# A decoder layer streamed from HBM: another order of the buffer slots, two more of them, and four small inputs made or fetched in another way

### What does this kernel compute?

```python
h = rms_norm(x, g_mix_pre)
c_q, c_kv, k_r, sq, sk, sv = split(h @ w_in)
out_a = mla_attention(...)                 # 8 heads, latents of 512, rotary by positions
out_b = swa_attention(..., sinks, rel_bias)  # 16 heads, window 128, T5 bias
mix = concatenate([out_a, out_b]) @ w_o
x = x + rms_norm(mix, g_mix_post)          # the residual needs x itself
h = rms_norm(x, g_ffn_pre)
ff = (silu(h @ w_gate) * (h @ w_up)) @ w_down
x = x + rms_norm(ff, g_ffn_post)
```

### Which lines change?

Slots are now listed in the order in which they open, so that a load goes to the next slot that will be free. The tiles `kt` and `qa` give two more slots, for one load each. Tiles move to make room, `own` becomes a ring of four. The bias is read in long rows: one run of 1984 floats for each query row, in place of 8 rows of 192. The residual is copied out of `x_raw` by ScalarE, chunk by chunk, instead of being read a second time; the matrix of ones is set by GpSimd; the positions come as one row and are spread over the partitions by a matmul. One load of the output projection goes ahead of the matmuls of the latent output.

```diff
+RUN = (S_HEADS // 2 - 1) * BAND + KEYS
+OPENED = {FIRST - 1: HIGH_SLOTS, N_UQ + 2: [S_KT], N_WO: [S_SP], N_WO + 1: [S_ONCE, S_QA], N_WO + 2: [S_SPT],
+          N_WO + 7: [S_ROWS, S_TURNED]}
 def places():
-    place = [n % RING for n in range(N_HIGH)]
-    after = HIGH_SLOTS + [(N_HIGH + i) % RING for i in range(RING)]
...
-    cycle = [RING, RING + 1] + ring[:BETWEEN] + list(range(RING + 2, RING + EXTRA)) + ring[BETWEEN:]
...
+    place, before = list(range(RING)), [None] * RING
+    for m in range(N_ALL - RING):
+        if place[m] not in ONCE:
+            place.append(place[m])
+            before.append(m)
+        place += OPENED.get(m, [])
+        before += [None] * len(OPENED.get(m, []))
+    return place[0:N_ALL], before[0:N_ALL]
...
             def load(n):
                 if BEFORE[n] is not None:
                     sync.wait_ge(used, BEFORE[n] + 1)
-                elif n in range(N_HIGH, N_HIGH + FREED):
+                elif PLACE[n] in HIGH_SLOTS:
                     sync.wait_ge(used, FIRST)
-                elif n == N_MORE:
+                elif PLACE[n] == S_SP:
                     sync.wait_ge(E["turned"], S_GROUPS)
-                elif n == N_MORE + 1:
+                elif PLACE[n] == S_KT:
+                    sync.wait_ge(E["s_scores"], S_GROUPS)
+                elif PLACE[n] in (S_ONCE, S_QA):
+                    sync.wait_ge(E["a_scores"], PAIRS)
+                elif PLACE[n] == S_SPT:
                     sync.wait_ge(E["s_valued"], S_GROUPS)
                     sync.wait_ge(E["peak"], S_GROUPS + PAIRS)
-                elif n == N_ONCE:
-                    sync.wait_ge(E["a_scores"], PAIRS)
-                elif n > N_MORE:
+                elif PLACE[n] in (S_ROWS, S_TURNED):
                     sync.wait_ge(E["oa_mm"], KL)
...
-                if k == 2:
-                    sync.dma_start(pos_i[:, :], positions.broadcast_to([P, S])).then_inc(pos_ready, 16)
...
+            nc.gpsimd.memset(ones, 1.0).then_inc(E["ones_laid"], 1)
...
+                if k >= OWNS:
+                    pool.wait_ge(used, first_no(k - OWNS) + 1)
+                nc.gpsimd.tensor_copy(own[:, k % OWNS, 0:T], f(x_hi[:, k, WINDOW:KEYS]))
...
+            act.dma_start(pos_i[:, :], positions).then_inc(pos_ready, 16)
...
+                copy(x_own[:, k, :], x_raw[:, k, WINDOW:KEYS]).then_inc(E["x_kept"], 1)
...
-                        act.dma_start(sp_[T * h:T * h + T, :, :],
-                                      bass.AP(tensor=band_row.tensor, offset=h * BAND,
-                                              ap=[[1, T], [2 * BAND, S_PAIRS], [1, KEYS]])).then_inc(bias_in, 16)
+                        act.dma_start(sp_flat[T * h:T * h + T, 0:RUN],
+                                      bass.AP(tensor=band_row.tensor, offset=h * S_PAIRS * BAND,
+                                              ap=[[1, T], [1, RUN]])).then_inc(bias_in, 16)
...
-            act.dma_start(x_own[:, :, :], x_own_in).then_inc(own_in, 16)
...
+                    mm(bank[7][:, :], ones_row[:, :], pos_f[:, :], True, True).then_inc(E["pos_spread"], 1)
...
             w_o(6)
+            w_o(7)
...
-            w_o(7)
```

More of the change, by code:

```diff
@@ L83 @@
 EXTRA = 4
-N_MORE = N_WO + 15
-BETWEEN = 6
-N_ONCE = N_MORE + 2
 HIS = 3
+OWNS = 4
 FREED = HIS + 2
 HIGH_SLOTS = [RING + EXTRA + 1 + i for i in range(FREED)]
-N_HIGH = FIRST + RING
+S_SP, S_SPT, S_ROWS, S_TURNED, S_ONCE = range(RING, RING + EXTRA + 1)
+S_KT, S_QA = HIGH_SLOTS[-1] + 1, HIGH_SLOTS[-1] + 2
+ONCE = (S_ONCE, S_KT, S_QA)
+OPENED = {FIRST - 1: HIGH_SLOTS, N_UQ + 2: [S_KT], N_WO: [S_SP], N_WO + 1: [S_ONCE, S_QA], N_WO + 2: [S_SPT],
+          N_WO + 7: [S_ROWS, S_TURNED]}
 X_SEMS = 4
@@ L124, in places @@
 def places():
-    place = [n % RING for n in range(N_HIGH)]
-    after = HIGH_SLOTS + [(N_HIGH + i) % RING for i in range(RING)]
-    place += [after[i % len(after)] for i in range(N_MORE - N_HIGH)]
-    ring = [after[(N_MORE - N_HIGH + i) % len(after)] for i in range(len(after))]
-    cycle = [RING, RING + 1] + ring[:BETWEEN] + list(range(RING + 2, RING + EXTRA)) + ring[BETWEEN:]
[L131 to L137, removed]
+    place, before = list(range(RING)), [None] * RING
[6 more added lines that the diff above has]
+    return place[0:N_ALL], before[0:N_ALL]
 PLACE, BEFORE = places()
@@ L188, in fixed_matrices @@
     return np.concatenate([np.eye(P, dtype=np.float32), np.tile(eye, (2, 2)), np.tile(rot, (2, 2)),
-                           np.kron(np.eye(2, dtype=np.float32), rot), np.ones((P, P), np.float32),
+                           np.kron(np.eye(2, dtype=np.float32), rot),
                            np.tile(eye[::-1], (2, 1))], axis=1)
@@ L205, in visible, with build @@
     return np.tile(m, (2, 1))
-def build(nc, x_t, x_own_in, gain_in_two, positions, small_in, matrices_in, mask_in, buckets, rel_bias, w_first, w_stream, out):
+def build(nc, x_t, gain_in_two, positions, small_in, matrices_in, mask_in, buckets, rel_bias, w_first, w_stream, out):
     ctx = ExitStack()
@@ L231, in build @@
         spots = ([8 * i for i in range(RING)] + [A + kb for kb in (72, 64, 0, 16, 40)]
-                 + [HI0 + 8 * i for i in range(HIS)] + [A + 8, A + 24])
+                 + [HI0 + 8 * i for i in range(HIS)] + [A + 8, A + 24, A + 56, A + 48])
         raw = [sb(f"raw{i}", kb, [P, 2048]) for i, kb in enumerate(spots)]
@@ L238, in build @@
         C = A + 80
-        own = sb("own", C, [P, KD, 2 * T], F32R)
+        own = sb("own", C + 4, [P, OWNS, 2 * T], F32R)
         own_x = sb("own_x", C + 8, [P, KD, T])
-        qn = sb("qn", C, [P, PAIRS, 2, T])
-        x_own = sb("x_own", C + 8, [P, KD, T])
+        qn = sb("qn", C + 4, [P, PAIRS, 2, T])
+        x_own = sb("x_own", C, [P, KD, T])
         cos_t = sb("cos_t", C + 12, [P, S])
@@ L248, in build @@
         skv_own = sb("skv_own", C + 17, [T, 256])
-        matrices = sb("matrices", C + 18, [P, 5 * P + T])
-        ident, stacked, rot_stacked, rot, ones = (matrices[:, P * i:P * i + P] for i in range(5))
+        SHIPPED = 4 * P + T
+        matrices = sb("matrices", C + 18, [P, SHIPPED + P])
+        ident, stacked, rot_stacked, rot = (matrices[:, P * i:P * i + P] for i in range(4))
+        ones = matrices[:, SHIPPED:SHIPPED + P]
         fold_m = stacked[:, 0:T]
-        fold_back = matrices[:, 5 * P:5 * P + T]
+        fold_back = matrices[:, 4 * P:SHIPPED]
         small = sb("small", C + 21, [P, SMALL])
@@ L279, in build @@
         band = sb("band", A + 69.5, [S_HEADS, BAND])
-        pos_i = sb("pos_i", A + 71, [P, S], I32)
+        pos_i = sb("pos_i", A + 71, [1, S], I32)
+        pos_f = sb("pos_f", A + 77, [1, S])
+        ones_row = sb("ones_row", A + 79, [1, P])
         ang, kk, kh = (sb(n, A + 73 + 2 * i, [P, S]) for i, n in enumerate(("ang", "kk", "kh")))
         mask = sb("mask", A + 70, [P, S])
-        sp_ = sb("sp", A + 72, [P, S_PAIRS, KEYS])
+        sp_flat = sb("sp", A + 72, [P, S_PAIRS * BAND])
+        sp_ = sp_flat[:, :].rearrange("p (s n) -> p s n", s=S_PAIRS)[:, :, 0:KEYS]
         c_rows = sb("c_rows", A, [P, KT, LORA])
@@ L310, in build @@
         qa = sb("qa", A + 48, [P, KL, HEADS, T])
-        oa = sb("oa", A + 48, [P, KL, HEADS, T])
-        probs = sb("probs", C, [P, PAIRS, S])
+        oa = sb("oa", C + 4, [P, KL, HEADS, T])
+        probs = sb("probs", C + 4, [P, PAIRS, S])
         qa_rows = [sb(f"qa_rows{i}", C + 12 + 2 * i, [P, LORA]) for i in range(2)]
@@ L315, in build @@
         junk = sb("junk", A + 42, [P, LORA])
[L318 to L322, removed]
+        o_rows = [sb(f"o_rows{i}", C + 4 + 2 * i, [P, 512]) for i in range(2)]
+        mg = sb("mg", C + 8, [P, KD, T])
+        m_sq = sb("m_sq", A + 36, [P, KD, T])
+        x1_g = sb("x1_g", C + 4, [P, KD, T])
+        x1 = sb("x1", C, [P, KD, T])
         n_m, n_root, n_y, n_a, r_post, r_ffn = (sb(n, A + 62 + 0.25 * i, [P, T]) for i, n in enumerate(
@@ L337, in build @@
         band_row = nc.dram_tensor("band_row", (S_HEADS, BAND), F32, kind="Internal").ap()
-        w_in = [sem(f"w_in{i}") for i in range(RING + EXTRA + 1 + FREED)]
+        w_in = [sem(f"w_in{i}") for i in range(S_QA + 1)]
         tail_in, gain_in = sem("tail_in"), sem("gain_in")
@@ L344, in build @@
             sem(n) for n in ("small_ready", "matrices_ready", "mask_ready", "pos_ready", "rel_ready"))
-        band_moved, bias_in, own_in, y_out = (sem(n) for n in ("band_moved", "bias_in", "own_in", "y_out"))
+        band_moved, bias_in, y_out = (sem(n) for n in ("band_moved", "bias_in", "y_out"))
         w_hi, w_lo, used = sem("w_hi"), sem("w_lo"), sem("used")
@@ L358, in build @@
         E = {name: sem(name) for name in " ".join((
-            "x_taken x_low own_ready x_summed ones_made band_mm band_made angle_made sines",
-            "cos_made own_in_turn",
+            "x_taken x_low own_ready x_kept x_summed ones_made band_mm band_made angle_made sines",
+            "cos_made own_in_turn ones_laid pos_made pos_spread pos_taken",
```

(40 more changed lines are left out.)

### What did one profiled run look like?

The page is one execution under the profiler, slowest core; times in us unless marked ns, Lnnn a source line. Parts: engine busy times, 40 slices in busy tenths (PEclk is TensorE's granted clock), DMA queues, the critical chain, the costliest instruction groups (busy, mean ns, idle before and its releaser), DMA issues.

```text
span 581.8 us, 6145 instructions; the slowest of 8 cores (576.3 to 581.8 us)
## 1 busy us (share of the span) xinstructions
PE 473.7 (81%) x2612; PEld 239.4 (41%) x2612; DVE 109.5 (19%) x214; ACT 102.8 (18%) x211; POOL 60.7 (10%) x76
## 2 busy tenths in 40 slices
PE   3999999999999979999986766767767668666664
PEld 3777764454444534444431321312224435333332
DVE  4599815144400041000000000000000000000001
ACT  5546523353212210101110000010000010000000
POOL 2466801111000030000000000000000000000000
PEclk9999999999999979999999999999999999999999
DMA  7999999999699999999999999999999999999994
GB/s 189 335 317 326 309 311 337 342 344 344 225 309 337 342 350 344 342 310 339 348 343 346 347 311 339 353 343 346 348 307 341 346 348 344 345 311 346 346 346 161
DMA packets 31020, 189.36 MB, mean 325 GB/s; under 512 B 3549, under 2 KB 4622, under 8 KB 9744
## 3 DMA queue, kind: packets, MB, share of 16 engines
q1 hardware_dynamic: 29324, 187.06, 95.4%
q10 hardware_dynamic: 1668, 1.90, 1.4%
HBM read 188.40 MB, written 0.54 MB: 325 GB/s over the span
## 4 chain that ended last, share of the span: by engine, by line
DMA 52%; PE 39%; DVE 5%; ACT 1%; issue 1%; POOL 0%; DVEq 0%; SPq 0%
DMA raw<-w_stream 52%; PE bank L390 38%; DVE ang L809 1%; DMA raw<-w_first 1%; DVE low L817 1%; DVE x_lo L809 1%; PE bank L1251 0%; PE bank L1298 0%; PE bank L1168 0%; ACT sp L638 0%; DVE kk L809 0%; POOL sp L501 0%; DVE kk L834 0%; ACT sq L534 0%; DVE own_x L850 0%
## 5 line engine op out<-in xcount | busy, mean ns | idle before, releaser
L390 PE MATMUL bank<-raw,x_g 128*64 128x512 f32 x704 | 165.2, 607 | 47.4 <-DMA raw<-w_stream 43.2
L390 PE MATMUL bank<-raw,hid 128*64 128x256 f32 x704 | 85.4, 385 | 43.4 <-DMA raw<-w_stream 43.3
L390 PEld LDWEIGHTS bank<-raw,x_g 128*64 128x64 f32 x704 | 47.3, 138 | 155.5 <-issue 93.4
L390 PEld LDWEIGHTS bank<-raw,hid 128*64 128x64 f32 x704 | 49.2, 136 | 78.5 <-DMA raw<-w_stream 42.6
L1057 DVE TENSOR_TENSOR gu<-bank,r_ffn 128x512 f32<-128x512 f32 x11 | 7.6, 692 | 216.7 <-PE bank L390 216.7
L390 PE MATMUL bank<-high,x_hi 128*128 128x512 f32 (+1 forms) x80 | 31.1, 389 | 9.9 <-DVE low L817 9.9
L508 POOL TENSOR_TENSOR hid<-gu,act_h 128x256 f32<-128x256 f32 x11 | 8.0, 727 | 229.8 <-ACT act_h L755 229.8
L390 PE MATMUL bank<-low,x_hi 128*128 128x512 f32 (+1 forms) x80 | 30.5, 382 | 0.0
L390 PE MATMUL bank<-high,x_lo 128*128 128x512 f32 (+1 forms) x80 | 30.4, 380 | 0.0
L390 PE MATMUL bank<-raw,mix 128*64 128x512 f32 x128 | 29.7, 600 | 0.5 <-ACT mix L534 0.5
L534 ACT ACTIVATE g_rows<-bank 128x512 f32<-128x512 f32 x11 | 6.6, 597 | 108.5 <-PE bank L390 108.5
(11 more groups left out here) (210 smaller groups left out, 431.1 us busy)
## 6 DMA issues: line engine op xcount, KB each, us to landing
raw<-w_stream SPq DMA_DIRECT2D x166, 1024.0 KB, 32.8
raw<-w_first SPq DMA_DIRECT2D x16, 416.0 KB, 13.5
x_raw<-x_t SPq DMA_DIRECT2D x16, 256.0 KB, 12.8
raw<-w_stream SPq DMA_DIRECT2D x2, 512.0 KB, 31.2
sp<-band_row ACTq DMA_DIRECT2D x2, 384.0 KB, 26.6
x_own<-x_own ACTq DMA_DIRECT2D x1, 512.0 KB, 6.4
matrices<-matrices SPq DMA_DIRECT2D x1, 352.0 KB, 14.1
pos_i<-positions SPq DMA_DIRECT2D x1, 256.0 KB, 10.8
```

The source lines that it names most:

```text
L390: return nc.tensor.matmul(out_, lhs, rhs, start=first, stop=last)
```

### How long did it take before?

| what | before |
|---|---|
| profiled execution; its span on the slowest core | 583.6 us; 581.8 us |
| moved by DMA, mean rate | 189.36 MB, 325 GB/s |
| rate in 180 to 200 us; in 300 to 400 us | 347 GB/s; 341 GB/s |
| TensorE busy in 100 us from 200; from 300 | 95.31 us; 70.30 us |
| chain that ended last | DMA 52%, PE 39%, DVE 5% |
| queue 10 (ScalarE's): packets, MB, share of 16 engines | 1668, 1.90, 1.4% |
| `pos_i`, one transfer; `matrices`, one transfer | 256.0 KB; 352.0 KB |

### What did the forecast say?

The prediction took DMA's loads to set the end: 583.9 us less 5.5 for the hole, 1.8 for bytes and 0.7 for long rows gave 575.9 us. It stated 576.3 us, range 573.5 to 580.5.

### What happened to the run time?

Change in run time: -1.4%.

The kernel after takes 575.63 us (median of four runs, 575.22 to 576.62). Against the runs of the kernel before, the ratio is 0.9861, with a 95% interval of 0.9843 to 0.9880: 8.1 us of 583.9, between 7.0 and 9.2. Runs that took some per cent longer, with cores at a lower granted clock, are left out unless they are named; here that is one of the kernel before, at 605.99 us. The profiled execution took 576.62 us; its slowest core has a span of 574.8 us.

What follows compares the result with a forecast made beforehand.

Steps and rivals of the forecast that it cites:

- the sum: Whole kernel: 583.9 - 5.5 - 1.8 - 0.7 = 575.9 us, stated as 576.3 us.
- The bound: From 300 us on: loads set the end; TensorE works 70 of 100 us, DMA is full at 341 GB/s.
- The hole's cause: SyncE's queue stands 20.5 us until about 140 us and 13.4 us until about 153.6 us; DMA drains, slots 31 to 33 free.
- The hole's price: DMA idle around 148 us: 5.6 us in four windows; closing it should gain about 5.5 us.
- The step that doesn't stand by itself: Whole kernel: whatever shortens DMA's work or fills its hole moves the end, so 5.5, 1.8 and 0.7 us add.
- the last two terms: DMA transfers: fewer bytes, net 1.8 us; long bias rows on queue 10, perhaps 0.7 us.
- The two new slots: First stage: load 48 goes into `kt` at about 120 us; six loads of 3 us each then lie behind 148 us.
- The savings: Transfers: x's second read 1.5 us, positions 0.8, ones 0.2, bias 0.7 more, net 1.8; long rows 0.7; together 2.5 us.
- The added work: Early on ScalarE, DVE and TensorE: a few microseconds beside a full DMA, off the path.
- The way to a slower kernel that the forecast named: First stage delays TensorE, slots open beyond some 12 us margin, 10 us hole elsewhere: 587 us; slower by over 0.5%: 0.05.

### Why the sum was right, and what its parts were worth

The main cause of the 8.1 us: SyncE's queue issues loads in one order, and a load whose slot was not yet open held back three whose slots had been free for 24 to 32 us. DMA, which sets the end, ran dry around 150 us. With only the order of the slots changed, the hole closed and the kernel took 580.1 us instead of 583.8; the rest, to 575.6 us, came with the savings in transfers, and those count only once the hole is closed.

- **The bound.** The prediction took DMA as what sets the end, since TensorE works 70 of 100 us after 300 us. That held: TensorE is busy for 72 of 100 us there now and still waits for weights.
- **The hole's cause.** The prediction put the hole down to SyncE's queue, which stood 20.5 us for the window probabilities and 13.4 us for the last maxima while other slots were open. That held: both stops vanished, and DMA's share went from 0.37 to 0.99 in 150 to 155 us. The Trainium skill, "DMA: Bandwidth & Descriptors", section "Anatomy of one DMA — SWDGE (gpsimd) path", says that DMA engines don't wait on semaphores and that any such wait is held on the issuing sequencer before dispatch; the section is on transfers that GpSimd issues. The trace agrees for SyncE's: with the two waits charged to its queue, loads with open slots stayed unissued behind them and DMA went idle.
- **The hole's price.** 5.5 us was forecast; the order alone gave 4.3 us (2.9 to 5.6). The 5.6 us of idle time were read on the slowest core; over the same windows the eight cores of before stood idle for 2.6 to 6.9 us, 4.7 on average. Since another core ends last from run to run, the average may be the better measure; no run shows that. The forecast is some 1 us above what was measured, inside the interval.
- **The step that doesn't stand by itself: the terms were added.** The forecast summed 5.5 us for the hole, 1.8 for bytes and 0.7 for long rows, and held that whatever shortens DMA's work moves the end as long as slots open in time. It didn't say that the last two terms hang on the first. With the old order of slots and all the savings the kernel took 584.9 us, ratio 1.002: nothing of the 2.5 us. Ahead of the hole a saved byte only lets DMA run dry sooner, as its restart hangs on the last maxima of attention, made at 153.8 us before and at 154.0 us in that run; idle time on the slowest core grew from 5.6 to 10.7 us. The residual's second read was issued at 148.4 us and landed 6.4 us later, so it lay in the hole and can have cost little there. For the change as a whole the adding holds, because it closes the hole as well. That the sum also met the size is in part luck: the hole gave 1.2 us less than forecast and the savings 1.1 us more.
- **The two new slots.** The forecast counted on a load going into the key tile early. Without both slots the kernel took 576.4 us, ratio 0.9866 beside 0.9861. They aren't needed: the order alone puts five loads of 3 us behind the place where DMA drained, and the next slots open in time.
- **The savings.** 2.5 us forecast, 3.6 us (uncertain by some 2) measured between the order alone and the order with the savings but without the two slots. Put back one by one into the kernel after, the second read of x cost 0.6 to 1.0 us, where 1.5 was forecast, and 256 KB of additional rows 0.8 to 1.0 us, where 0.8 was forecast; neither is clear of the intervals. The bias comes to zero in DMA's busy time, 6.5 us in short rows and 6.3 in long ones; the forecast had 0.7 us lost to its bytes and 0.7 won by its rows. These parts make about 2 us; the other 1.5 lie within the uncertainty and are left open. A rival for them was not tried with the order alone: the positions read 128 times from one row. With only the order changed, the four cores with a slow start ended last, at 575.9 to 579.3 us, and the other four at 572.3 to 574.4, near the 570.7 to 574.8 of the kernel after. Added to the kernel after, the same read cost 0.2 to 0.6 us beyond its bytes. The Trainium skill, "HBM Reference", section "Specifications (TRN2)", gives about 358 GB/s as the share of a core when both cores of a pair stream. The traces lie a little below: 339 to 343 GB/s in long stretches with all eight cores at work, and prices by bytes were taken at 341.
- **The added work.** The forecast put it off the path, and it stayed there: 16 copies of 240 ns on ScalarE, and TensorE came to the end of the first stage at 83.7 us against 83.9 before. TensorE did meet the loads later, at 306.2 us instead of 295.8 on the profiled cores, and had the slack. The way to a slower kernel that the forecast named, slots that open later and a hole of 10 us elsewhere, didn't come about; its 587 us is also a little high, as 10 us on the sum of 575.9 make 586.

### What carries over to other kernels?

When one queue issues the loads in order, list the buffers by the time at which they open, and look in the trace of the queue for long waits with open buffers behind them; here that was worth 4.3 us, and two more buffers nothing that the runs show. Before adding up gains, ask for each where it goes: a saving ahead of a stall that something else ends can be lost in that stall, as it was here, so test the parts in both orders. Read idle time from all the cores, not only from the slowest.

### What did the runs show of the chip?

A transfer that reads one 2 KB row for all 128 partitions, issued at about 5 us on all eight cores, held some cores' DMA up. In the four profiled kernels that have it, 12 of 32 cores moved 182 to 203 GB/s in the first 15 us and the others 227 or more; in the six without it, all 48 moved 233 or more, also where 128 different rows took its place. Which cores it meets differs between these four, and why was not tried. With only the order changed the four cores that started so were the four longest; with the row added to the kernel after they weren't.

Where a lower granted clock falls decides whether it costs time. In the profiled run of after, core 0 and then core 2, from 165 to 560 us:

```profile
165.00:560.00 395.00, 337.49 (x1850) 154.23 (x1850) 19.18 (x36) 33.22 (x65) 12.73 (x17) 0.91 1.00 339
```
```profile
165.00:560.00 395.00, 309.86 (x1822) 140.83 (x1822) 19.18 (x36) 33.21 (x65) 12.73 (x17) 1.00 1.00 339
```

Core 0 had a mean granted clock of 0.91 and 28 us more of busy TensorE, at the same 339 GB/s; its span was 572.1 us, that of core 2 574.8. Its clock was low, 0.81 to 0.85, only from some 210 to 400 us. There the time that TensorE had to spare took it up: TensorE was busy for 98.60 of 100 us from 300, and DMA stayed full.

In the profiled run of the kernel after with its bias read in short rows again, the clock fell earlier. Core 0 there, from 87 to 140 and from 140 to 180 us:

```profile
87.00:140.00 53.00, 52.49 (x234) 25.25 (x231) 21.45 (x56) 19.09 (x46) 5.54 (x5) 0.83 0.99 338
140.00:180.00 40.00, 40.00 (x126) 15.35 (x124) 11.09 (x25) 6.25 (x17) 1.47 (x1) 0.81 0.85 280
```

With a clock of 0.81 to 0.83 while slots hang on attention's work, DMA's share fell to 0.85, and it was 0.87 from 180 to 300 us; the core's span was 594.3 us. The bias isn't the reason: in another run of that same kernel two cores with a mean granted clock of 0.99 had spans of 570.1 and 574.6 us, and the six with 0.86 to 0.94 had 590.7 to 593.3.
